# Sample attention on pairs of sequences: one 128-row softmax chain laid into the next pair's transposes and compress steps

## The chip, the cores and the metric

The kernel runs on one core of a Trainium2 chip. TensorE (PE) multiplies, VectorE (DVE), ScalarE (ACT) and GpSimd (POOL) work on rows, and SyncE (SP) issues DMAs; each engine takes its own instructions in order, and semaphores tie them together. The metric is the device time of one execution in microseconds (us). The profiled execution is one such run with the hardware profiler on.

## The reference, cut to what matters

A decoder layer is computed for 1,024 prompt tokens and for 8 sample sequences of 8 new tokens each. A sample sequence has 4,096 past tokens in 32 pages, which a page table places in the cache. Its attention has three branches:

```
k_cmp = rms_norm(compress(full[:, :, 0], ...)); v_cmp = compress(full[:, :, 1], ...)
o_cmp, p_cmp = attend_dense(q, k_cmp, v_cmp, ...)          # 255 compressed blocks
idx = select_blocks(p_cmp.sum(axis=2), qpos, n_sel)        # best 16 of 65 blocks of 64 keys
o_sel = sel_attend(q, qpos, idx, kb, vb, rel_bias)         # softmax over the chosen blocks
o_win, _ = attend_dense(q, window keys, window values, ...)  # the last 512 tokens
o_c = g[0] * o_cmp + g[1] * o_sel + g[2] * o_win
```

A cache row holds, for two KV heads of 64, the raw key and value (for compress), the selected-branch key and its value: 4 x 128 floats, 2 KB a token, 256 KB a page. The choice of blocks is a mask on scores over all 4,096 keys, so every page is read in full.

## The kernel before, in words

`build_program` runs stages one after the other, with a barrier between them: projections, the HGRN branch, attention rows, bias strips, then `sample_attention_stage` (the stage that changes), prompt compress (`pc_`), prompt attention, S5, and the trunk. Nothing of another stage overlaps this one.

In the stage a *unit* is two pages (256 tokens), 16 units a sequence. R = 64 rows (8 heads x 8 new tokens). SP loads whole pages into `pages`, which holds one sequence (L496 to L511): for each page it reads the page number from `table` in SBUF with `value_load` (L501), and issues one DMA of 256 KB (L510). Before the first page of a unit it waits until the unit's old content was transposed, paired and its values were copied. POOL regroups the raw columns (`paired`, L524) and copies the values out of the page (`vals`, L533). PE transposes four raw and two key blocks of a unit (L643, L646), ACT copies both from PSUM. For a sequence, PE then multiplies the compress weights (32 steps of 510 columns, L660), the queries with the window keys and with eight pieces of 512 keys (L653), and works through the softmax chain: compressed keys and scores, window probabilities (L695 to L700), block scores, the mask and the maximum on DVE, the exponential on ACT (L611), 32 transposes of the scores (L724) and 32 value products (L732). The next sequence's 16 units are transposed in the gaps of this chain. A loop (`Fori`) runs seven sequences, and the eighth follows without a next one. ACT issues all other loads, among them 8 + 8 tiny ones a sequence (L584, L590), and at the start seven constants and 24 pieces of bias (L554 to L559).

Of the kernel before, what the change touches and what calls it, by code (L numbers as in the profile page):

```python
# [420 lines left out]
def sample_attention_stage(nc, cache, page_table, win_cache, heads_t, qkv, tok, strips, w1_in, w2_in, pe_in,  # L421
# [5 lines left out]
    NU = PAST // 256  # L427
    NPG = PAST // 128
    NS = PAST // 64 + 1
    R = NH * ST  # L430
    KEYS = PAST + ST
    with ExitStack() as ctx:
# [3 lines left out]
        pages = sb("pages", [P, NU, 2, 512])  # L436
        paired = sb("paired", [P, 4, 4, 2, HD])
        vals = sb("vals", [P, NU, 2, P])
        raw_t = sb("raw_t", [P, 4, 8, NU * 16])
        keys_t = sb("keys_t", [P, KEYS])  # L440
        scores = sb("scores", [R, KEYS])
        near_bias = sb("near_bias", [R, 256 + ST])
        probs_t = sb("probs_t", [P, 2 * NU + 1, R])
# [4 lines left out]
        hid = sb("hid", [P, 2, 2, NB])  # L448
        k_norm = sb("k_norm", [P, HD])
        cmp_kv = sb("cmp_kv", [P, 2, 2, P])  # L450
        cmp_sq = sb("cmp_sq", [P, 2, P])
        cmp_ssq = sb("cmp_ssq", [P, 4])
        cmp_kt = sb("cmp_kt", [P, NB])
        cmp_s = sb("cmp_s", [R, NB])
        cmp_bias = sb("cmp_bias", [R, NB])
        cmp_pt = sb("cmp_pt", [P, 2, R])
# [4 lines left out]
        blk_rep = sb("blk_rep", [R, NS])  # L461
        top = sb("top", [R, 16])
        mask = sb("mask", [R, NS])
        win = sb("win", [P, 4, 256])
        win_kt = sb("win_kt", [P, WINDOW + ST])
        win_s = sb("win_s", [R, WINDOW + ST])
        win_bias = sb("win_bias", [R, WINDOW + ST])
        win_pt = sb("win_pt", [P, 5, R])
        new_v = sb("new_v", [ST, 2, P])
        q_diag = sb("q_diag", [P, R])  # L470
        near = sb("near", [R, 264])
        gates = sb("gates", [R, 3])
        cols = sb("cols", [R, 16])
        out_rows = sb("out_rows", [R, HD])
        out_cols = sb("out_cols", [HD, R])
        table = sb("table", [1, SB * NPG], I32)
        ps = ctx.enter_context(nc.psum_tensor("sa_ps", [P, 8, BANK], F32))
        names = ("const_in table_in bias_in zeroed bias_set pe_done hid_bias_set small_in win_in unit_in tr unit_copied val_copied "
                 "hid_mm gelu_done sel_mm sel_biased out2_mm var_set root kv_set kt_tr kt_copied cs_mm cs_neg cs_exp cs_norm cpt_tr cpt_copied "
                 "oc_mm blk_copied rep_mm sel_neg sel_exp spt_tr spt_copied os_mm wk_tr wk_copied ws_mm ws_neg ws_exp wpt_tr wpt_copied ow_mm "  # L480
                 "gate_exp out_set ot_tr ot_copied out_stored out_free passed oc_copied new_pt_copied pairs_set").split()
        ahead = "ot_copied cs_mm ws_mm ow_mm os_mm out_set out_free spt_copied wpt_copied".split()

        ahead_by = {"tr": 2 * NU, "pairs_set": NU, "val_copied": NU}
        S = {n: new_sem("sa_" + n, ahead_by.get(n, 1 if n in ahead else 0)) for n in names}
        unit_in = [sem(f"unit_in{u}") for u in range(NU)]
        block = ctx.enter_context(nc.Block())
        U_KEYS, U_NORM = 2, 4
        NPT = 5
        strip_q = lambda w, q, lo, n: strips[w, :, lo - q:lo - q + n]  # L490
        cmp_far = 192
        mn = ctx.enter_context(nc.allow_non_contiguous_dma(reason="small strided tables, once"))

        @block.sync
        def _(sp):
            sp.dma_start(table[:], page_table).then_inc(S["table_in"], 16)  # L496
            sp.wait_ge(S["table_in"], 16)
            with sp.Fori(0, SB) as b:
                for u in range(NU):
                    for j in range(2):  # L500
                        page = sp.value_load(table[0:1, bass.ds(b * NPG + (2 * u + j), 1)], min_val=0, max_val=cache.shape[0] - 1)  # L501
                        if j == 0:

                            sp.wait_ge(S["tr"], b * (2 * NU) + (2 * u + 2))
                            sp.sem_inc(S["passed"], 1)
                            sp.wait_ge(S["pairs_set"], b * NU + (u + 1))
                            sp.sem_inc(S["passed"], 1)
                            sp.wait_ge(S["val_copied"], b * NU + (u + 1))
                            sp.sem_inc(S["passed"], 1)
                        sp.dma_start(pages[64 * j:64 * j + 64, u].rearrange("p t c -> p (t c)"),  # L510
                                     cache[page].rearrange("(p t) c -> p (t c)", t=2)).then_inc(unit_in[u], 16)  # L511

        @block.gpsimd
        def _(pool):
            pool.memset(q_diag[:], 0.0).then_inc(S["zeroed"], 1)
            pool.wait_ge(S["zeroed"], 1)

            def pair(b, d, u):

                pool.wait_ge(unit_in[u], b * 32 + (32 * d + 32))  # L520

                pool.wait_ge(S["tr"], b * (2 * NU) + (2 * NU * (d + 1) + 2 * u - 7))
                pool.sem_inc(S["passed"], 1)
                pool.tensor_copy(paired[:, u % 4], pages[:, u, :, 0:256].rearrange("p t (s d) -> p s t d", d=HD)).then_inc(S["pairs_set"], 1)  # L524

            def sequence(b, more):

                pool.wait_ge(S["os_mm"], b + 1)
                pool.sem_inc(S["passed"], 1)
                for u in range(NU):  # L530
                    pool.wait_ge(unit_in[u], b * 32 + 32)
                    pool.sem_inc(S["passed"], 1)
                    pool.tensor_copy(vals[:, u], pages[:, u, :, 384:512]).then_inc(S["val_copied"], 1)  # L533
                if more:
                    for u in range(NU):
                        pair(b, 1, u)
                pool.wait_ge(S["ot_copied"], b + 2)
                pool.sem_inc(S["passed"], 1)
                pool.dma_start(out_t[:, bass.ds(b * ST + TP, ST)].rearrange("(h d) q -> d h q", d=HD), out_cols[:].rearrange("d (h q) -> d h q", q=ST)).then_inc(S["out_stored"], 16)
                pool.wait_ge(S["out_stored"], b * 16 + 16)  # L540
                pool.sem_inc(S["out_free"], 1)

            for u in range(NU):
                pair(0, 0, u)
            with pool.Fori(0, SB - 1) as b:
                sequence(b, True)
            sequence(SB - 1, False)

        @block.scalar
        def _(act):  # L550
            n_const = 0
            for dst, src in ((w1[:], w1_in), (w2[:], w2_in), (pe_cols[:], pe_in), (k_norm[:], qk_norm[1:2, :].to_broadcast([P, HD])),
                             (overlap[:], overlap_in), (rep[:], rep_in), (ident[:], ident_in)):
                act.dma_start(dst, src).then_inc(S["const_in"], 16)  # L554
            for q in range(ST):
                act.dma_start(near[q:R:ST], strip_q(0, q, STRIP_AT - 256, 264)).then_inc(S["bias_in"], 16)
                act.dma_start(win_bias[q:R:ST], strip_q(1, q, STRIP_AT - WINDOW, WINDOW + ST)).then_inc(S["bias_in"], 16)
                lo = STRIP_AT - (PAST - (CMP_LEN - 1)) + CMP_STRIDE * cmp_far - q
                act.dma_start(cmp_bias[q:R:ST, cmp_far:].unsqueeze(2), strips[0, :, lo:lo + CMP_STRIDE * (NB - cmp_far)].rearrange("h (i s) -> h i s", s=CMP_STRIDE)[:, :, 0:1]).then_inc(S["bias_in"], 16)  # L559
# [3 lines left out]
            def copy_units(b, d, first, last):  # L563

                for u in range(first, last):
                    A = 2 * (u % 2)
                    act.wait_ge(S["tr"], b * (2 * NU) + (2 * NU * (d + 1) + 2 * u + 1))
                    act.activation(raw_t[:, :, :, u * 16:(u + 1) * 16], ps[:, A, :].rearrange("p (s r i) -> p s r i", s=4, r=8), ACT.Copy)
                    act.wait_ge(S["tr"], b * (2 * NU) + (2 * NU * (d + 1) + 2 * u + 2))
                    act.activation(keys_t[:, u * 256:(u + 1) * 256], ps[:, A + 1, 0:256], ACT.Copy).then_inc(S["unit_copied"], 1)  # L570

            def sequence(b, more):

                act.wait_ge(S["cs_mm"], b + 1)
                act.wait_ge(S["ws_mm"], b + 1)
                act.wait_ge(S["ow_mm"], b + 1)
                act.wait_ge(S["os_mm"], b + 1)
                act.wait_ge(S["out_set"], b + 1)
                act.sem_inc(S["passed"], 1)
                at = b * ST + TP  # L580
                for g in range(NG):
# [21 lines left out]
                if more:  # L603
                    act.wait_ge(S["sel_mm"], b * 9 + 9)
                    copy_units(b, 1, 0, U_NORM)
# [1998 lines left out]
```

## Time before, and its profile

| what | time |
|---|---|
| median of 3 runs (lowest, highest) | 3907.52 us (3895.93, 3907.86) |
| the profiled execution | 3907.58 us |
| span of its trace, first to last instruction | 3905.9 us |
| PE busy in the span | 3297.4 us (84%) |
| first DMA of the stage that changes | at 1206.73 us |
| first DMA of the stage after it | at 1969.22 us |

All positions are microseconds from the start of the span. The stage takes 762.5 us of it. A matmul in f32 appears as two instructions. Matmuls are pipelined: of a group of n that starts at a and lasts d, the pitch is about (d - duration of one) / (n - 1).

### The profile page before, as it was taken

The page shows a single profiled execution, that of the slowest core. Times are in us where ns is not written, and L with a number is a line of the kernel's source. Part 1 is how long each engine was busy: PE and PEld are TensorE (multiplying, and loading weights), DVE is VectorE, ACT ScalarE, POOL GpSimd, SP SyncE. Part 2 cuts the span into 40 slices and gives each one's busy share as a digit, 9 for nine tenths or more (in the row PEclk, how much of TensorE's full clock was granted, in tenths as well). Part 3 has the DMA queues.
Part 4 walks back from the last instruction along what each step waited for, and adds up shares of the span by engine and source line. Part 5 has one row for each costly group of instructions (what it writes and reads, how often), then busy time and mean ns, then how long its engine had stood idle before and what let it go on. Part 6 is the DMA issues. An engine that isn't in the chain of part 4 may idle for free. (4 is left out here: it accounts for less than half of the span.)

```text
span 3905.9 us, 50019 instructions
## 1 busy us (share of the span) xinstructions
PE 3297.4 (84%) x18149; PEld 2925.4 (75%) x18149; DVE 1342.9 (34%) x3010; ACT 809.3 (21%) x1460; POOL 363.3 (9%) x482
## 2 busy tenths in 40 slices
PE   7999799999924888888758999537699799999999
PEld 6999799898923555555447878425499699999999
DVE  4111223334260223333315554693344422212221
ACT  3100101101001222233215454200222222101110
POOL 0011111111011222222100000000000200000000
PEclk9999888888756898888869897655799899999999
DMA  3222212202056344443030110110433111221122
GB/s 134 80 78 77 77 51 68 85 34 85 29 184 183 100 116 109 110 109 95 6 103 20 39 39 22 34 13 26 175 128 125 50 43 43 80 98 48 43 80 87
DMA packets 124248, 303.22 MB, mean 78 GB/s; under 512 B 37203, under 2 KB 61490, under 8 KB 122658
## 3 DMA queue, kind: packets, MB, share of 16 engines
q1 hardware_dynamic: 83066, 227.74, 19.3%
q0 software_dynamic: 15776, 56.93, 3.8%
q10 hardware_dynamic: 25232, 16.36, 1.5%
q8 instruction: 94, 1.54, 0.2%
q14 instruction: 80, 0.65, 0.1%
HBM read 233.49 MB, written 71.03 MB: 78 GB/s over the span
## 5 line engine op out<-in xcount | busy, mean ns | idle before, releaser
L2186 PE MATMUL tr_ps<-tr_act_in_r,tr_w_hi 128*128 128x364 f32 (+1 forms) x2496 | 487.2, 331 | 0.0
L2186 PEld LDWEIGHTS tr_ps<-tr_act_in_r,tr_w_hi 128*128 128x128 f32 x2496 | 428.5, 189 | 0.0
L2186 PE MATMUL tr_ps<-tr_wide_r,tr_w_hi 128*128 128x364 f32 (+1 forms) x1632 | 317.4, 330 | 0.0
L2186 PE MATMUL tr_ps<-tr_act_in_r,tr_w_r 128*128 128x364 f32 (+1 forms) x1248 | 278.9, 332 | 29.8 <-POOL tr_act_in_r L2167 22.4
L2186 PEld LDWEIGHTS tr_ps<-tr_wide_r,tr_w_hi 128*128 128x128 f32 x1632 | 279.0, 189 | 0.0
L54 PE MATMUL hg_ps<-tokens_hi,hg_gw_r 128*128 128x364 f32 (+1 forms) x576 | 226.8, 394 | 29.5 <-POOL hg_gw_r L1406 19.8
L2186 PEld LDWEIGHTS tr_ps<-tr_act_in_r,tr_w_r 128*128 128x128 f32 x1248 | 218.3, 190 | 32.9 <-issue 24.6
L660 PE MATMUL sa_ps<-sa_raw_t,sa_w 128*128 128x510 f32 x512 | 221.0, 592 | 3.6 <-issue 2.8
L55 PE MATMUL hg_ps<-tokens_r,hg_gw_hi 128*128 128x364 f32 (+1 forms) x576 | 219.9, 382 | 0.0
L2337 DVE TENSOR_TENSOR tr_w_r<-tr_w,tr_w_hi 128x1024 fp32r<-128x1024 f32 (+2 forms) x76 | 103.7, 1365 | 336.6 <-ACT tr_w_hi L2259 336.6
L56 PE MATMUL hg_ps<-tokens_hi,hg_gw_hi 128*128 128x364 f32 (+1 forms) x576 | 218.1, 379 | 0.0
L2186 PE MATMUL tr_ps<-tr_wide_r,tr_w_r 128*128 128x364 f32 (+1 forms) x816 | 181.0, 330 | 10.9 <-DVE tr_w_r L2337 10.9
L660 PEld LDWEIGHTS sa_ps<-sa_raw_t,sa_w 128*128 128x128 f32 x512 | 96.6, 190 | 122.6 <-issue 122.6
L2259 ACT ACTIVATE tr_w_hi<-tr_w 128x1024 fp32r<-128x1024 f32 (+2 forms) x76 | 89.1, 1173 | 373.5 <-DMA tr_w<-w_down_in 190.4
L54 PEld LDWEIGHTS hg_ps<-tokens_hi,hg_gw_r 128*128 128x128 f32 x576 | 135.0, 234 | 35.0 <-issue 23.2
L2186 PEld LDWEIGHTS tr_ps<-tr_wide_r,tr_w_r 128*128 128x128 f32 x816 | 142.1, 189 | 11.3 <-issue 11.3
L54 PE MATMUL np_ps<-np_wt_hi,tokens_r 128*128 128x388 f32 (+1 forms) x432 | 146.7, 340 | 1.2 <-issue 1.2
L55 PE MATMUL np_ps<-np_wt_r,tokens_hi 128*128 128x388 f32 (+1 forms) x432 | 146.8, 340 | 0.0
L56 PE MATMUL np_ps<-np_wt_hi,tokens_hi 128*128 128x388 f32 (+1 forms) x432 | 146.3, 339 | 0.0
L524 POOL COPY sa_paired<-sa_pages 128x512 f32<-128x512 f32 x128 | 104.1, 826 | 361.2 <-PE sa_ps L643 269.4
L1435 ACT ACTIVATE hg_g_stage<-hg_ps 128x364 f32<-128x364 f32 (+1 forms) x72 | 33.3, 471 | 487.2 <-PE hg_ps L56 487.2
L55 PEld LDWEIGHTS hg_ps<-tokens_r,hg_gw_hi 128*128 128x128 f32 x576 | 134.0, 233 | 0.0
(531 smaller groups left out, 5788.7 us busy)
## 6 DMA issues: line engine op xcount, KB each, us to landing
sa_pages<-cache_in SPq DMA_DIRECT2D x256, 256.0 KB, 3.6
tr_w<-w_gate_up_in SPq DMA_DIRECT2D x44, 512.0 KB, 3.6
proj_feat<-hg_g_stage POOLq DMA_DIRECT2D x24, 544.0 KB
tr_act_in<-proj_feat SPq DMA_DIRECT2D x24, 544.0 KB, 5.5
hg_gw<-w_gates_in SPq DMA_DIRECT2D x24, 512.0 KB
tr_w<-w_down_in SPq DMA_DIRECT2D x16, 704.0 KB, 4.1
np_wt<-w_tok_in SPq DMA_DIRECT2D x6, 1552.0 KB, 7.0
proj_tok<-np_stage_t POOLq DMA_DIRECT2D x48, 194.0 KB, 2.2
```

What stands on the lines that cost most here:

```text
L54: pe.matmul(out, w_lo, x_hi, start=first, stop=False)
L55: pe.matmul(out, w_hi, x_lo, start=False, stop=False)
L56: return pe.matmul(out, w_hi, x_hi, start=False, stop=last)
L524: pool.tensor_copy(paired[:, u % 4], pages[:, u, :, 0:256].rearrange("p t (s d) -> p s t d", d=HD)).then_inc(S["pairs_set"], 1)
L660: last = pe.matmul(ps[:, 4 + s, 0:2 * NB], w1[:, s, j], raw_t[:, 2 * s:2 * s + 2, j % 8, j // 8:j // 8 + NB], start=(j == 0), stop=(j == 15))
L1435: act.activation(g_stage[:, s, a:z], ps[:, 5 + c, 0:z - a], ACT.Copy).then_inc(g_copied, 1)
L2186: last = pe.matmul(ps[:, 3 * bs + c, 0:z - a], wp, xp[:, k, a:z], start=(k == 0 and n == 0), stop=(k == len(tiles) - 1 and n == 2))
L2259: act.activation(w_hi[:, s, 0:n], w[:, s, 0:n], ACT.Copy).then_inc(w_hi_set, 1)
L2337: dve.tensor_tensor(w_lo[:, s, 0:n], w[:, s, 0:n], w_hi[:, s, 0:n], ALU.subtract).then_inc(w_split, 1)
```

## The change

`sample_attention_stage` is written anew; nothing else is touched.

- Two sequences share the 128 rows (H = 64 rows each, R = 128); softmax, mask, exponential and transposes of scores are done once for the pair. Products whose result has 64 rows are written to PSUM rows 0 to 63 for the one and 64 to 127 for the other sequence.
- Pages arrive in two parts: `rows_of_unit` brings the first 384 floats of each token into a ring of 7 units, `values_of_unit` the last 128 straight into `vals`, so that POOL copies no values. Each part reads the page number again. Rows wait until the unit 7 places earlier was transposed.
- All loads and stores of the steady state are on SP's queue, in one order written out by hand; the gates are 48 small DMAs, once.
- Compress runs in two halves of 32 steps (254 and 256 columns), and the pair's chain is laid between the next sequence's transposes and steps. The loops are unrolled.
- ACT issues the constants, the 24 pieces of bias and then the two halves of `rep`; PE waits for all eight constants.
- Sums with a maximum become one `tensor_tensor_reduce`; half of the score pieces and probabilities are copied by ACT, half by DVE; key copies go to DVE.

The diff, cut to its core:

```diff
-        pages = sb("pages", [P, NU, 2, 512])
+        pages = sb("pages", [P, RING, 2, 384])
-                for u in range(NU):
-                    for j in range(2):
-                        page = sp.value_load(table[0:1, bass.ds(b * NPG + (2 * u + j), 1)], ...)
--                        sp.dma_start(pages[64 * j:64 * j + 64, u].rearrange("p t c -> p (t c)"),
-                                     cache[page].rearrange("(p t) c -> p (t c)", t=2)).then_inc(unit_in[u], 16)
+            def page_of(b, u, j):
+                at = b * NPG + 2 * u + j
+                return sp.value_load(table[0:1, at:at + 1], min_val=0, max_val=cache.shape[0] - 1)
+            def rows_of_unit(U):
+                b, u = divmod(U, NU)
+                if U >= RING:
+                    sp.wait_ge(S["keys_tr"], U - RING + 1)
+                for j in range(2):
+                    sp.dma_start(pages[64 * j:64 * j + 64, U % RING],
+                                 cache[page_of(b, u, j)].rearrange("(p t) c -> p t c", t=2)[:, :, 0:384]).then_inc(unit_in[U % RING], 16)
+            def values_of_unit(b, u):
+                for j in range(2):
+                    sp.dma_start(vals[64 * j:64 * j + 64, b % 2, u],
+                                 cache[page_of(b, u, j)].rearrange("(p t) c -> p t c", t=2)[:, :, 384:512]).then_inc(S["vals_in"], 16)
+            for U in range(RING):
+                rows_of_unit(U)
...
+            for U in range(RING, SB * NU + HU):
+                if U < SB * NU:
+                    rows_of_unit(U)
+                for n in range(2 * (U - RING), 2 * (U - RING) + 2):
+                    if n < 3 * 2 * NH:
+                        gate_column(*divmod(n, 3))
...
+                p, i = divmod(U - (NU + HU), 2 * NU)
+                if i == 0 and p >= 1:
+                    sp.wait_ge(S["pv_mm"], 9 * p)
+                    new_values(p)
+                if p >= 0 and i < 24:
+                    for v in range(4 * i // 3, 4 * (i + 1) // 3):
+                        values_of_unit(2 * p + v % 2, v // 2)
+                if i == 4 and p >= 1:
+                    store(p - 1)
+                if i == 20 and 0 <= p < NP - 1:
+                    sp.wait_ge(S["ow_mm"], p + 1)
+                    window_rows(p + 1)
...
 @block.scalar
+            for s in range(2):
+                act.dma_start(rep[H * s:H * (s + 1), H * s:H * (s + 1)], rep_in).then_inc(S["const_in"], 16)
 @block.tensor
+            pe.wait_ge(S["const_in"], N_CONST)
+            def key_scores(p, n):
+                for s in range(2):
+                    done = pe.matmul(ps[H * s:H * (s + 1), n % 4, :], queries(2 * p + s), keys_t[:, s, n * BANK:(n + 1) * BANK], ...)
+            def value_products(p, m):
+                if m == 0:
+                    pe.wait_ge(S["vals_in"], 16 * 4 * NU * (p + 1))
+                for i in range(4):
+                    n = 4 * m + i
+                    for s in range(2):
+                        done = pe.matmul(ps[H * s:H * (s + 1), 6, 0:P], probs_t[:, n % 12, H * s:H * (s + 1)], vals[:, s, n // 2, n % 2], ...)
+            for p in range(NP):
+                b = 2 * p + 1
...
+                window_scores(p)
+                for n in range(32):
+                    compress_step(b, 1, n)
+                    if n % 4 == 1:
+                        key_scores(p, n // 4)
+                window_probs(p)
+                if p + 1 < NP:
...
+                    for n in range(32):
+                        compress_step(b + 1, 1, n)
+                        if n >= 6 and n % 3 == 0 and n < 30:
+                            turn_probs(p, n // 3 - 2)
+                        if n >= 10 and n % 3 == 1:
+                            value_products(p, n // 3 - 3)
+                else:
...
```

## Rows read from the trace of the kernel before

**Rows 1.** Busy time by stretch: the start, and the second sequence.
```profile
core 0: us, PE busy (x) PEld busy (x) DVE busy (x) ACT busy (x) POOL busy (x), PEclk, DMA share, GB/s
1208.00:1245.00 37.00, 14.16 (x66) 14.08 (x67) 0.00 (x0) 0.17 (x1) 2.45 (x4) 0.50 0.96 215
...
1353.70:1440.50 86.80, 71.37 (x333) 45.12 (x333) 27.71 (x69) 26.59 (x50) 19.90 (x33) 0.90 0.40 104
```

**Rows 2.** Timeline of PE, second sequence: start, length, line, shapes, count, [idle before].
```profile
1353.68 27.62 PE L660 MATMUL sa_ps<-sa_raw_t,sa_w 128*128 128x510 f32 x64 [0.51 <-issue]
...
1383.56 6.34 PE L653 MATMUL sa_ps<-sa_keys_t,sa_q_diag 128*64 128x512 f32 x14
...
1426.86 3.64 PE L724 MATMUL sa_ps<-sa_ident,sa_scores 64*128 64x64 f32 x32 [4.47 <-ACT sa_scores L611]
...
1430.54 8.24 PE L732 MATMUL sa_ps<-sa_vals,sa_probs_t 128*64 128x128 f32 x64
```

**Rows 3.** Instructions of L501 (page number), SP: count, ns min/median/max.
```profile
L501 SPq FUSED_REGOPS  x504: 37/152/183, 1208.7 to 1845.0; - x168
L501 SPq TENSOR_LOAD <-sa_table x256: 263/267/496, 1208.1 to 1844.7; - x128
L501 SPq SEQ_ASSERT  x256: 18/18/37, 1208.9 to 1845.2; - x128
```

**Rows 4.** Instructions of L510 (page DMA), SP: count, ns min/median/max.
```profile
L510 SPq FUSED_REGOPS  x256: 37/37/48, 1209.4 to 1845.3; - x128
L510 SPq MOVE sa_pages<-cache_in x256: 29/29/38, 1209.5 to 1845.4; - x128
L510 SPq DMA_DIRECT2D sa_pages<-cache_in x256: 468/469/541, 1209.5 to 1845.5; - x128
```

**Rows 5.** Timeline of SP: two pages of one unit, then a stretch of eleven.
```profile
1212.62 1.78 SPq L510 DMA_DIRECT2D sa_pages<-cache_in  x2
...
1274.95 15.43 SPq L510 DMA_DIRECT2D sa_pages<-cache_in  x11
```

**Rows 6.** DMA issues of other shapes, one line each: ns min/median/max.
```profile
L2105 SPq DMA_DIRECT2D tr_w<-w_gate_up_in x44: 333/333/340, 3057.3 to 3741.9; - x44
...
L905 SPq DMA_DIRECT2D pc_raw<-proj_tok x4: 595/608/640, 1969.2 to 1971.2; - x4
...
L590 ACTq DMA_DIRECT2D sa_gates<-proj_tok x64: 284/291/385, 1271.1 to 1891.5; - x64
```

**Rows 7.** DMA issues of the stage: count, KB each, median us to landing.
```profile
sa_pages<-cache_in SPq DMA_DIRECT2D x256, 256.0 KB, 3.6
```

**Rows 8.** Timeline of all engines at the stage's start.
```profile
1221.66 13.81 PE L627 MATMUL sa_ps<-sa_pe_cols,sa_w 128*128 128x1 f32 x64 [22.18 <-DMA sa_ident<-ident_in]
...
1243.25 0.78 ACTq L559 DMA_DIRECT2D sa_cmp_bias<-strips  x1
...
1244.65 1.11 PE L643 MATMUL sa_ps<-sa_ident,sa_paired 128*128 128x128 f32 x4 [9.18 <-ACT sa_hid_bias L561]
```

**Rows 9.** Timeline of PE: 64-row products, one half and alternating halves.
```profile
1310.50 1.97 PE L699 MATMUL sa_ps<-sa_win,sa_win_pt 128*64 128x128 f32 x8 [0.95 <-DVE sa_win_pt L810]
...
2576.20 2.99 PE L1796 MATMUL ss_ps<-ss_u,ss_w_t 128*64 128x136 f32 x24
```

**Rows 10.** Busy time in these two stretches, columns as in rows 1.
```profile
1310.50:1312.40 1.90, 1.90 (x9) 1.57 (x9) 0.00 (x0) 0.00 (x0) 0.00 (x0) 0.50 0.60 160
2576.20:2579.20 3.00, 2.98 (x25) 2.56 (x24) 2.90 (x3) 1.87 (x2) 0.00 (x0) 0.50 0.87 87
```

**Rows 11.** Timeline: the last sequence's chain, PE, and the next stage's first DMA.
```profile
1918.62 1.99 PE L682 MATMUL sa_ps<-sa_w,sa_hid 128*128 128x64 f32 x16
...
1949.71 3.64 PE L724 MATMUL sa_ps<-sa_ident,sa_scores 64*128 64x64 f32 x32 [15.27 <-ACT sa_scores L611]
...
1953.39 9.61 PE L732 MATMUL sa_ps<-sa_vals,sa_probs_t 128*64 128x128 f32 x64
...
1969.22 2.59 SPq L905 DMA_DIRECT2D pc_raw<-proj_tok  x4
```

More of the change, by code:

```diff
@@ L470, in sample_attention_stage @@
[L470 to L475, printed above, removed]
+        win_pt = sb("win_pt", [P, 4, R])
+        win_new = sb("win_new", [ST, R])
+        new_v = sb("new_v", [ST, 2, 2, P])
+        new_k = sb("new_k", [P, 2, SB * ST])
+        q_diag = sb("q_diag", [P, SB, NH, ST])
+        gates = sb("gates", [R, NP, 3])
@@ L513, in _ @@
+            p, i0 = NP - 1, SB * NU + HU - (NU + HU) - 2 * NU * (NP - 1)
+            for i in range(i0, 24):
+                for v in range(4 * i // 3, 4 * (i + 1) // 3):
+                    values_of_unit(2 * p + v % 2, v // 2)
+            store(NP - 1)
+            for n in range(2):
+                sp.wait_ge(out_stored[n], 64 * NP // 2)
         @block.gpsimd
         def _(pool):
+            pool.memset(rep[:], 0.0).then_inc(S["zeroed"], 1)
             pool.memset(q_diag[:], 0.0).then_inc(S["zeroed"], 1)
-            pool.wait_ge(S["zeroed"], 1)
@@ L518, in pair @@
[L518 to L547, printed above, removed]
+            pool.memset(hid[:, :, :, NB:NB + 1], 0.0).then_inc(S["zeroed"], 1)
+            for U in range(SB * NU):
+                pool.wait_ge(unit_in[U % RING], 32 * (U // RING + 1))
+                if U >= 3:
+                    pool.wait_ge(S["raw_tr"], U - 2)
+                pool.tensor_copy(paired[:, U % 3], pages[:, U % RING, :, 0:256].rearrange("p t (s d) -> p s t d", d=HD)).then_inc(S["paired_set"], 1)
@@ L616, in _, with rows_out @@
-            copy_units(0, 0, 0, NU)
-            act.wait_ge(S["zeroed"], 1)
-            with act.Fori(0, SB - 1) as b:
-                sequence(b, True)
-            sequence(SB - 1, False)
+            act.wait_ge(S["hid_bias_set"], 1)
+            def rows_out(b, half):
+                for u in range(HU * half, HU * half + HU):
+                    U = b * NU + u
+                    act.wait_ge(S["raw_tr"], U + 1)
+                    act.activation(raw_t[:, :, :, u * 16:(u + 1) * 16], ps[:, U % 2, :].rearrange("p (s r i) -> p s r i", s=4, r=8), ACT.Copy).then_inc(S["raw_copied"], 1)
@@ new lines, in gelu, with biased @@
+            def gelu(b):
+                if b:
+                    act.wait_ge(S["out2_mm"], b)
+                for kv in range(2):
+                    act.wait_ge(S["hid_mm"], 2 * b + kv + 1)
+                    act.activation(hid[:, kv, :, 0:NB], ps[:, 4 + kv, :].rearrange("p (g i) -> p g i", g=2)[:, :, 0:NB], ACT.Gelu_apprx_tanh, bias=hid_bias[:, kv:kv + 1]).then_inc(S["gelu_done"], 1)
+            def biased(p, n):
+                act.wait_ge(S["sel_mm"], 8 * p + n + 1)
+                act.activation(scores[:, n * BANK:(n + 1) * BANK], ps[:, n % 4, :], ACT.Identity, bias=near[:, 0:1]).then_inc(S["sel_biased_a"], 1)
@@ new lines, in exp_piece, with probs_out @@
+            def exp_piece(p, n):
+                c = cols[:, 12 + n:13 + n]
+                s = scores[:, n * 1024:(n + 1) * 1024] if n < 4 else scores[:, PAST:KEYS]
+                act.activation(s, s, ACT.Exp, bias=cols[:, 4:5], accum_out=c).then_inc(S["sel_exp"], 1)
+            def probs_out(p, m):
+                act.wait_ge(S["spt_tr"], 8 * p + m + 1)
+                if m >= 3:
+                    act.wait_ge(S["pv_mm"], 9 * p + m - 2)
+                act.activation(probs_t[:, 4 * (m % 3):4 * (m % 3) + 4].rearrange("p a r -> p (a r)"), ps[:, m % 4, :], ACT.Copy).then_inc(S["spt_copied_a"], 1)
@@ L741, in _, with turn_unit @@
-            transpose_units(0, 0, 0, NU)
-            with pe.Fori(0, SB - 1) as b:
-                sequence(b, True)
-            sequence(SB - 1, False)
+            def turn_unit(b, u):
+                U = b * NU + u
+                V = U // 2
+                pe.wait_ge(unit_in[U % RING], 32 * (U // RING + 1))
+                pe.wait_ge(S["paired_set"], U + 1)
+                if U >= 2:
+                    pe.wait_ge(S["raw_copied"], U - 1)
+                for sg in range(4):
+                    done = pe.transpose(ps[:, U % 2, sg * P:(sg + 1) * P].rearrange("p (r i) -> p i r", r=8), paired[:, U % 3, sg].rearrange("p t d -> p (t d)"), ident[:])
+                done.then_inc(S["raw_tr"], 1)
+                if U % 2 == 0 and V >= 2:
+                    pe.wait_ge(S["keys_copied"], V - 1)
+                for t in range(2):
+                    at = 256 * (U % 2) + t * P
+                    done = pe.transpose(ps[:, 2 + V % 2, at:at + P], pages[:, U % RING, t, 256:384], ident[:])
+                done.then_inc(S["keys_tr"], 1)
@@ new lines, in compressed_out @@
+            def compressed_out(b):
+                pe.wait_ge(S["gelu_done"], 2 * b + 2)
+                if b % 2 == 0 and b:
+                    pe.wait_ge(S["out_set"], b // 2)
+                if b % 2:
+                    pe.wait_ge(S["wpt_copied"], b // 2 + 1)
+                for kv in range(2):
+                    for c in range(2):
+                        for g in range(2):
+                            at = ((kv * 2 + c) * 2 + g) * HD
+                            done = pe.matmul(ps[:, 6, at:at + HD], hid[:, kv, g, c * P:(c + 1) * P], w2[:, kv], start=True, stop=True)
+                done.then_inc(S["out2_mm"], 1)
@@ new lines, in window_keys, with window_scores @@
+            def window_keys(p, s):
+                pe.wait_ge(S["win_in"], 32 * (p + 1))
+                if s == 0 and p:
+                    pe.wait_ge(S["ot_copied"], p)
+                if s == 1:
+                    pe.wait_ge(S["kv_copied"], 2 * p + 1)
+                for a in range(4):
+                    done = pe.transpose(ps[:, 7 - s, a * P:(a + 1) * P], win[:, s, a, 0:P], ident[:])
+                done.then_inc(S["wk_tr"], 1)
+            def window_scores(p):
+                pe.wait_ge(S["wk_copied"], 2 * p + 2)
+                if p == 0:
+                    pe.wait_ge(S["small_in"], N_SMALL)
+                for s in range(2):
+                    b = 2 * p + s
+                    pe.matmul(ps[H * s:H * (s + 1), 7, :], queries(b), win_kt[:, s], start=True, stop=True)
+                    for k in range(2):
+                        done = pe.matmul(ps[H * s:H * (s + 1), 6, ST * k:ST * (k + 1)], queries(b), new_k[:, k, b * ST:(b + 1) * ST], start=True, stop=True)
+                done.then_inc(S["ws_mm"], 1)
@@ new lines, in turn_new_probs @@
+            def turn_new_probs(p):
+                pe.wait_ge(S["sel_exp"], 5 * p + 5)
+                pe.wait_ge(S["oc_read"], p + 1)
+                pe.transpose(ps[0:ST, 7, 0:P], scores[:, PAST:KEYS], ident[:]).then_inc(S["new_pt_tr"], 1)
+            def value_products(p, m):
+                pe.wait_ge(S["spt_copied_v"] if m % 2 else S["spt_copied_a"], 4 * p + m // 2 + 1)
+                if m == 0:
+                    pe.wait_ge(S["vals_in"], 16 * 4 * NU * (p + 1))
+                for i in range(4):
+                    n = 4 * m + i
+                    for s in range(2):
+                        done = pe.matmul(ps[H * s:H * (s + 1), 6, 0:P], probs_t[:, n % 12, H * s:H * (s + 1)], vals[:, s, n // 2, n % 2], start=(n == 0), stop=False)
+                done.then_inc(S["pv_mm"], 1)
@@ new lines, in new_value_products, with turn_out @@
+            def new_value_products(p):
+                pe.wait_ge(S["new_pt_copied"], p + 1)
+                for s in range(2):
+                    done = pe.matmul(ps[H * s:H * (s + 1), 6, 0:P], probs_new[:, H * s:H * (s + 1)], new_v[:, s, 0], start=False, stop=True)
+                done.then_inc(S["pv_mm"], 1)
+            def turn_out(p):
+                pe.wait_ge(S["out_set"], p + 1)
+                pe.transpose(ps[:, 7, 0:P], out_rows[:], ident[:]).then_inc(S["ot_tr"], 1)
+            for half in range(2):
+                for u in range(HU):
+                    turn_unit(0, HU * half + u)
+                compress_begin(0, half)
+                for n in range(32):
+                    compress_step(0, half, n)
@@ L782, in _ @@
+                    last.then_inc(S["sel_biased_v"], 1)
+                if more:
+                    keys_out(b + 1, 0)
+                dve.wait_ge(S["ws_exp"], p + 1)
+                dve.reciprocal(cols[:, 8:9], cols[:, 1:2])
                 dve.drain()
-                for c, m in ((0, P), (1, NB - P)):
-                    dve.tensor_tensor(cmp_sq[0:m, c], cmp_kv[0:m, 0, c], cmp_kv[0:m, 0, c], ALU.mult)
+                dve.tensor_tensor(cols[:, 8:9], cols[:, 8:9], gates[:, p, 2:3], ALU.mult)
@@ L838, in _ @@
                     dve.drain()
-                dve.tensor_scalar(mask[:], blk_rep[:], -1.0, NEG, ALU.is_gt, ALU.mult)
+                dve.tensor_scalar(mask[:], blk[:], -1.0, NEG, ALU.is_gt, ALU.mult)
+                dve.wait_ge(S["oc_mm"], p + 1)
+                dve.scalar_tensor_tensor(out=base[:], in0=ps[:, 7, 0:P], scalar=gates[:, p, 0:1], in1=base[:], op0=ALU.mult, op1=ALU.add).then_inc(S["oc_read"], 1)
+                if more:
+                    keys_out(b + 1, 6)
+                    keys_out(b + 1, 7)
@@ L844, in _ @@
                 dve.drain()
-                dve.tensor_reduce(cols[:, 6:7], scores[:], AX.X, ALU.max)
+                dve.tensor_reduce(cols[:, 6:7], cols[:, 18:21], AX.X, ALU.max)
                 dve.drain()
                 dve.tensor_scalar(cols[:, 4:5], cols[:, 6:7], -1.0, None, ALU.mult).then_inc(S["sel_neg"], 1)
-                for g in range(2):
-                    last = dve.tensor_scalar(out_rows[32 * g:32 * g + 32], ps[32 * g:32 * g + 32, 4, 128 + HD * g:128 + HD * (g + 1)], gates[32 * g:32 * g + 32, 0:1], None, ALU.mult)
```

630 lines of the change are left out of this document (356 added, 274 removed).

## The prediction

> **What bounds the kernel now.** I read the busy time by stretch first, to see what the stage costs and who works in it; then PE's timeline for one sequence, for where PE waits; then SP's own instructions and DMA issues, because the new code moves nearly everything onto that queue.
>
> The stage runs from 1206.7 to 1969.2, and a sequence in its middle takes 86.8 us, of which PE is busy 71.4 at a granted clock of 0.90 [rows 1]. DVE, ACT and POOL are each busy under 28 us, so PE and its waits set the length. The largest PE pieces are compress (27.62), key scores (14 instructions in 6.34, a pitch of 0.44, so 7.1 for 16), the value products (8.24) and the score transposes (3.64, after an idle 4.47 for the exponential) [rows 2]. The remaining 15 us a sequence are waits of the softmax chain. In the last sequence nothing covers that chain: 31 us lie between its compressed products and its score transposes, 15.27 of them in one wait [rows 11].
>
> SP is not on that path: it needs 32 issues a sequence. But it is not cheap either. To issue one page it loads the page number (267 ns), checks it (152 and 18), forms the address (37 and 29) and issues (469): 0.97 us, and with the gaps between them two pages without a wait start 1.78 - 0.47 = 1.31 apart [rows 3 to 5]. Eleven pages with their waits go at 1.50 each [rows 5]. So 32 pages take about 48 of the 86.8 us.
>
> **The change, part by part.**
>
> *PE gets shorter.* 64-row products alternate between the two halves of PSUM rows. The trace has that pattern in another stage: 136 columns alternating have a pitch of (2.99 - 0.43)/23 = 0.111, while 128 columns into one half have (1.97 - 0.42)/7 = 0.221, both at a granted clock of 0.50, 1.2 GHz [rows 9, 10]. Key scores and value products thus halve (7.1 to 3.5 and 8.2 to 4.1 a sequence), and score transposes serve two sequences (3.6 to 1.8). PE's 71.4 become about 62. The waits of the chain lie between other work now. Compress has twice the instructions at half the columns; each instruction of 510 columns has (27.62 - 0.59)/63 = 0.429 against 0.425 of pure columns at 2.4 GHz, so 64 more of them cost under 1 us.
>
> *DVE, ACT, POOL.* The mask and maximum, the exponential and the copies serve two sequences; POOL loses the value copies. All were under 28 us of 86.8 [rows 1], and all gains here are hidden by SP, below.
>
> *SP gets longer, and this is the point.* Each page now takes two transfers, rows and values, and each loads its page number anew: 512 transfers for 256. One 37 ns operation and its gap, which form the loop's table address, fall away: 1.31 becomes 1.22 if the issue itself stays at 0.469. The trace shows no issue of the new shape (64 partitions, two pieces each). The bounds are 0.333 for 128 rows in one piece and 0.608 for two pieces a row [rows 6], so 1.09 to 1.36 a transfer. I take 1.27, near the row of the same tile and a little dearer for the second piece. A sequence then costs SP 64 x 1.27 = 81 plus 16 waits and some small DMAs, about 85, against PE's 62. SP becomes the bound. Moving bytes is not: 256 KB now leave every 1.31 to 1.50 us at a landing of 3.6 [rows 5, 7], and the new queue offers them at half that rate.
>
> A rule of the Trainium skill speaks against the change here. "DMA: Bandwidth & Descriptors", Latency and other measured facts, puts the floor of a load into a register at about 600 ns; by it a transfer would cost 0.33 more and the kernel would come to about 4045. The trace has 256 such loads at a median of 267 and none above 496 [rows 3], so the row decides and I give that case no chance of its own.
>
> *SP stands still at the start.* The ring has 7 units. SP issues those 14 transfers (18 us) and some 14 small ones (7), until about 1234, and then `rows_of_unit(7)` waits for PE's first unit; all later rows, values and gates are queued behind it. PE in turn waits for eight constants, two of them (`rep`) behind the 24 pieces of bias on ACT's queue. Today ACT's last bias issue is at 1243.25 [rows 8], while page loads keep the DMA engines 96% busy [rows 1]. With only 14 loads I expect it near 1236; the `rep` issues and landing give 1240, the bias product 13.8 [rows 8], so first transposes at 1254.3 (today 1244.65 [rows 8]; bounds 1249 and 1262) and SP free at 1255.6.
>
> *SP stands still between pairs.* The order has values with 24 of 32 units. After them come rows alone, and there SP runs ahead until the ring is full. From the issue of the even sequence's last unit: rows 2.6, four values 5.1, seven units at 2.64, together 26. Until PE takes the next unit: landing 4.9, pairing and copies 2, half of compress 14.3, 32 transposes 3.6, the pair's 128 value-product instructions 8.2 at half of 0.129, other products 0.5, a cold start 1.7, one unit 0.9, together 36. So 10 us, three times: 30.
>
> *The sum.* From 1255.6: 498 transfers x 1.27 = 632.5; 121 waits x 0.1 = 12 (an operation of some 20 to 40 ns and its gap, as in rows 3 and 4); 48 gate columns x 0.35 [rows 6] = 17; 12 stores x 0.65, 12 window and new-value loads x 0.45, 2 bias copies = 14; the standing 30. The last values are issued at 1961. They then need 2.3 to land; all of the last pair's value products wait for them, and with five pieces of transposes take 13.5 (10.5 at full clock, 19 at half). The last chain is there by then: the last rows are issued some 60 us before the last values (46 transfers), and landing, compress with key scores (24) and the 31 us chain [rows 11] take about as long. Scaling, turning and copying 2, four stores 4.4, barrier 1.9. The next stage's first DMA comes at 1985 instead of 1969.2 [rows 11]: 16 us later. The profiled execution took 3907.58, 0.06 above the median, so the forecast is 3924, 0.4% slower.
>
> **Rivals.**
>
> *The issue is cheap* (the other side). The sum hangs on the price of a transfer: 0.01 us of it is 4.6 us (498 less some 42 that lie in the standing time). At 1.235, an issue of 0.485, nothing changes; at the lower bound 1.09 the gain is 66 us, 3842. For it: 128-row issues at 0.333. Against: the same tile's 64-partition issue was never below 0.468 in 256 [rows 4], and the new one has more pieces.
>
> *PE sets the pace.* If page numbers cost SP next to nothing, PE's 62 and some 5 of waits a sequence from 1254 on, the open chain and the stores end the stage near 1831: 3770. It takes over only below 0.98 a transfer. Against: SP's operations are strictly one after the other in rows 3 to 5.
>
> *The halves don't run side by side.* If products laid between full-width steps keep the pitch of one half, the value products cost 8.2 more in each of the three standing times and at the end: 33 us, 3957. For it: in rows 9 nothing else lies between the halves, and in the new order full-width steps do. The Trainium skill, "TensorEngine Tiling (Array Packing)", Key Properties, says that tiles run in parallel but that a change of mode drains the engine. No row here shows such a change's price.
>
> *The issue is dear*, 0.608, is the upper end of the forecast: 1.36, 41 us more, 3965.
>
> **How the numbers follow.** The forecast (SP's queue sets the pace at 1.21 to 1.36) gets 0.58, a cheap issue 0.27, PE 0.05, halves apart 0.10. A difference under 0.3%, 12 us, cannot be told from no change; that is a price between 1.21 and 1.26: 0.18 of the forecast's chance and 0.02 of the cheap issue's, 0.20. Slower: the other 0.40 of the forecast's and the 0.10, 0.50. Faster: the rest, 0.30. The range 3865 to 3970 takes in the forecast's own (3912 to 3965), the halves' case and most of the cheap issue, and leaves out PE's case and the lower end of the cheap issue.
>
> **What would show it.** In the changed profile SP's DMA issues of rows and values should follow each other at about 1.27 us with hardly a pause, except from 1234 to about 1255 and for 10 us before each odd sequence; two transfers of one page number each, 512 loads in all. PE should idle before the units' transposes, waiting for page DMAs, at a granted clock below 0.90, with at most 62 of each 88 us busy. Key scores should have a pitch of about 0.22 and value products 0.065 at full clock. The stage should last about 779 us. The prediction is wrong if transfers start under 1.2 apart, if SP waits for PE through most of the stage, or if PE's idle time ends by ACT or DVE.

## The result, and the profile after

The changed kernel takes 3954.12 us (median of 4 runs, 3947.4 to 3962.25) against 3906.53 for the kernel before (3895.93 to 3907.86): a ratio of 1.0129, 95% interval 1.0103 to 1.0155. That is slower, as forecast, and inside the range of 3865 to 3970, but 30 us above the 3924 of the forecast.

From the stage's first DMA (the page table) to the next stage's first, the profiled execution takes 816.5 us, 1198.99 to 2015.49, against 762.5 before. That is 54 us more where 16 were forecast. The span grew by only 47, because the untouched stages ahead ended 7.7 us sooner in this execution. Below, stage lengths are taken in this way, each from one execution. Over the thirteen profiled executions the untouched stages ahead differ by 11 us (they end at 1196.1 to 1206.8) and those behind by 26 (1920.1 to 1946.2), so a stage difference of 10 us needs rows that show where it arises. Of the runs with the values on two queues and the small constants first, one took 7133.2 us, and it is left out of that version's median and ratio.

Two sequences, even and odd, by stretch, with the columns of [rows 1]:

```profile
1364.10:1463.60 99.50, 64.49 (x332) 45.41 (x331) 19.27 (x57) 21.98 (x36) 9.88 (x16) 0.81 0.36 102
1463.60:1552.20 88.60, 61.08 (x414) 49.83 (x414) 15.02 (x25) 20.59 (x35) 9.81 (x16) 0.83 0.31 89
```

PE has 9 us less to do a sequence than in [rows 1] (62.8 on the mean), and the sequence still takes 94 us instead of 86.8. DVE, ACT and POOL do less than before, and the DMA engines are busy a third of the time. So look at what PE waits for, over the stage (total us, times, longest):

```profile
PE sa_ps L708 <- DMA sa_pages<-cache_in: 210.5, 47, 9.2
PE sa_ps L696 <- DMA sa_rep<-rep_in: 38.8, 1, 38.8
PE sa_ps L836 <- ACT sa_scores L635: 15.5, 4, 7.7
```

Before, PE's waits in the same places were these:

```profile
PE sa_ps L724 <- ACT sa_scores L611: 48.0, 8, 15.3
...
PE sa_ps L643 <- POOL sa_paired L524: 14.1, 11, 1.7
...
PE sa_ps L643 <- DMA sa_pages<-cache_in: 2.1, 2, 1.2
```

The softmax chain's wait for the exponential alone was 48 us; now it is 15.5, and 210.5 us go to page rows that have not landed. They are late because they are issued late: the rows of a page land 3.1 us after their issue (median), where a whole page took 3.6 [rows 7]. SP's timeline in a steady stretch, and its issues (ns, min/median/max):

```profile
1401.53 1.83 SPq L517 DMA_DIRECT2D sa_pages<-cache_in  x2
1404.14 1.84 SPq L522 DMA_DIRECT2D sa_vals<-cache_in  x2
1406.76 1.83 SPq L517 DMA_DIRECT2D sa_pages<-cache_in  x2
1409.35 1.84 SPq L522 DMA_DIRECT2D sa_vals<-cache_in  x2
```
```profile
L510 SPq TENSOR_LOAD <-sa_table x512: 262/268/916, 1200.2 to 1990.1; - x171
...
L517 SPq DMA_DIRECT2D sa_pages<-cache_in x256: 537/537/765, 1201.2 to 1930.1; - x128
...
L522 SPq DMA_DIRECT2D sa_vals<-cache_in x256: 537/537/621, 1317.4 to 1990.8; - x128
...
L533 SPq DMA_DIRECT2D sa_gates<-proj_tok x48: 272/440/528, 1248.8 to 1360.2; - x48
```

A pair of transfers starts every 2.61 us, 1.305 each, without a pause, and the issue of the new shape takes 0.537 where one piece took 0.469 [rows 4]. SP's own waits for PE:

```profile
SPq L510 <- PE sa_ps L714: 58.2, 8, 16.1
```

These 58.2 us are one stretch of 16.1 at the start, three of 13.5 between pairs, and nothing else of note. Apart from them SP only issues, up to the last values; then it waits 18.8 us for the last chain.

### The profile page after: what moved, and what is told of

Its sections match the earlier page's. It is cut to its first block and busy times, and to the rows that moved or that the text cites. A ratio compares the mean times of both kernels' runs of the same rounds, so it can differ in the third digit from the quotient of the medians.

```text
span 3952.9 us, 49340 instructions
## 1 busy us (share of the span) xinstructions
PE 3218.5 (81%) x18481; PEld 2936.1 (74%) x18481; DVE 1265.1 (32%) x2760; ACT 766.5 (19%) x1341; POOL 290.6 (7%) x348
## 5 line engine op out<-in xcount | busy, mean ns | idle before, releaser
L708 PE MATMUL sa_ps<-sa_ident,sa_paired 128*128 128x128 f32 x512 | 99.8, 329 | 216.6 <-DMA sa_pages<-cache_in 210.5
L725 PE MATMUL sa_ps<-sa_raw_t,sa_w 128*128 128x256 f32 (+1 forms) x1024 | 256.9, 398 | 4.0 <-ACT sa_raw_t L619 4.0
L708 PEld LDWEIGHTS sa_ps<-sa_ident,sa_paired 128*128 128x128 f32 x512 | 69.9, 168 | 237.0 <-DMA sa_pages<-cache_in 227.4
L725 PEld LDWEIGHTS sa_ps<-sa_raw_t,sa_w 128*128 128x128 f32 x1024 | 193.0, 198 | 62.4 <-issue 30.7
L948 DVE COPY sa_keys_t<-sa_ps 128x512 f32<-128x512 f32 x64 | 44.2, 691 | 467.7 <-PE sa_ps L714 467.7
```

The costliest lines, as they stand in the source:

```text
L708: done = pe.transpose(ps[:, U % 2, sg * P:(sg + 1) * P].rearrange("p (r i) -> p i r", r=8), paired[:, U % 3, sg].rearrange("p t d -> p (t ...
L725: done = pe.matmul(ps[:, 4 + kv, :].rearrange("p (g i) -> p g i", g=2)[:, :, i0:i0 + ni], w1[:, kv, j], raw_t[:, 2 * kv:2 * kv + 2, j % 8, ...
L948: dve.tensor_copy(keys_t[:, b % 2, v * BANK:(v + 1) * BANK], ps[:, 2 + V % 2, :]).then_inc(S["keys_copied"], 1)
```

## The experiments

Edits are to the changed kernel unless the text says otherwise; a ratio is to the kernel before, with its 95% interval.

**Values without their page numbers.**

```
-    cache[page_of(b, u, j)].rearrange(...)[:, :, 384:512]
+    cache[b * NPG + 2 * u + j].rearrange(...)[:, :, 384:512]
```

> The value transfers take pages in a fixed order instead of looking their page numbers up, so the values are those of other pages; bytes, pieces, waits and order stay. SP's queue sets the pace (my theory): each of the 256 value transfers loses its load, check and address work and starts about 0.58 after the one before it (issue 0.54 and a gap) instead of 1.31, 187 us of SP's time in all. SP then needs some 121 us a pair, less than PE's 126 of work, so PE and its waits take over at about 140 to 145 a pair instead of 188: 150 us less over the stage, a time of 3800 (3770 to 3840), and the standing of SP grows. Rival, the small pieces of the transfers or their bytes set the pace: nothing changes, 3954 within 8. Rival, the chain's waits in PE's order set the pace: under 20 us less, 3935 to 3954.

One run: 3829.57, inside the expected 3770 to 3840; stage 689.5, 127 less of the 150 expected. Bytes, pieces and waits are as before, so the bytes rival is out. PE's wait for page rows and SP's timeline:

```profile
PE sa_ps L708 <- DMA sa_pages<-cache_in: 96.3, 27, 7.0
```
```profile
1401.00 1.86 SPq L517 DMA_DIRECT2D sa_pages<-cache_in  x2
1402.91 2.54 SPq L522 DMA_DIRECT2D sa_vals<-cache_in  x4
```

Value transfers now start 0.64 apart, not the 0.58 expected: an issue that follows another at once took 0.602 at the median. And PE still waits 96 us for page rows, whose own transfers kept their price.

**Gate columns left out.** The line that fetches them is removed, and their buffer zeroed.

> The 48 gate columns are not fetched (the buffer is set to zero, so the gates are wrong); nothing else changes. SP's queue sets the pace: 48 starts 0.577 apart fall away, 28 us, and everything behind them comes that much earlier: 3926 (3918 to 3934). If SP only bounds some stretches and PE or the chain the rest: under 10 us, 3944 to 3954.

3924.96, ratio 1.0065 (1.0041 to 1.0088); stage 788.1, 28.4 less. Each small issue on SP counts in full.

**The ring cut to 5 units** (`RING = 5`).

> The changed kernel with 5 units of page buffers instead of 7. SP's standing is the time in which the ring is full, so each of the four (at the start, and three between pairs) grows by what two units of rows cost SP, 4 x 1.31 = 5.2 us: 21 us more, 3975 (3968 to 3990), with PE's work unchanged. If the bound were the transfers' bytes, or PE and its chain: 3950 to 3958.

3974.98, ratio 1.0180 (1.0145 to 1.0214); stage 836.8, 20.3 more. SP's wait:

```profile
SPq L510 <- PE sa_ps L714: 80.4, 8, 20.9
```

It was 58.2 with a longest of 16.1. In the trace the three stretches between pairs grew from 13.5 each to between 18.5 and 18.8, and the one at the start from 16.1 to 20.9, so the standing is the full ring, as the prediction had it.

**The small constants first.** The two `rep` issues move ahead of the 24 bias pieces on ACT's queue.

> The changed kernel with the two small constants (rep) issued ahead of the 24 bias pieces on ACT's queue instead of behind them; all else stays. PE's start waits for them, and SP behind PE's first unit, so by my theory first transposes come at about 1228 instead of 1244, SP's 16 us at the start shrink to almost nothing, and all of SP's list comes that much earlier: 3938 (3930 to 3946). If the large weights, not the two small pieces, end PE's wait: 3950 to 3956.

3945.48, ratio 1.0088 (1.0058 to 1.0118). The interval overlaps that of the change, so by time alone this is unclear; the stage shrank to 797.9, 18.6 less. PE's and SP's timelines at the start:

```profile
1216.74 13.81 PE L696 MATMUL sa_ps<-sa_pe_cols,sa_w 128*128 128x1 f32 x64 [20.66 <-DMA sa_rep<-rep_in]
1231.16 1.11 PE L708 MATMUL sa_ps<-sa_ident,sa_paired 128*128 128x128 f32 x4 [0.60 <-ACT sa_hid_bias L612]
```
```profile
1232.82 0.29 SPq L528 DMA_DIRECT2D sa_new_v<-qkv_rows  x1
1234.12 1.94 SPq L517 DMA_DIRECT2D sa_pages<-cache_in  x2
```

First transposes come 27.9 us after the stage's start instead of 45.4, and SP goes on after 1 us where it stood 16.1; its three stretches between pairs stay at 13.5.

**One piece instead of two.**

```
-    cache[page_of(b, u, j)].rearrange("(p t) c -> p t c", t=2)[:, :, 384:512]
+    cache[page_of(b, u, j)].rearrange("(p t) c -> p (t c)", t=2)[:, 384:640]
```

> The changed kernel with each value transfer taking, per partition, one run of 256 numbers instead of two of 128 (the last 128 are another row's first, so the values are wrong); bytes, counts, page numbers and waits stay. It tests the price of the second piece: the issue should fall from 0.537 to the 0.469 of one piece, and some 228 of the 256 value transfers lie in stretches that SP bounds: 0.068 x 228 = 16 us less, 3938 (3930 to 3946). If the price of an issue doesn't hang on pieces, or doesn't bound: 3950 to 3957.

3941.27, ratio 1.0101 (1.0068 to 1.0135), again unclear by time alone; stage 805.9, 10.6 less. The issue's median fell from 0.537 to 0.487, and value transfers start 1.254 apart at the median instead of 1.307: 0.053 x 228 = 12 us. So the second piece costs about 0.05 of the 0.07 expected. The row transfers' issue, whose shape is unchanged, rose from 0.537 to 0.557 at the median, so its price does not hang on the shape alone.

**The kernel before, each page number loaded twice.** This asks whether SP had room before the change.

> The kernel before with each page number loaded twice, the first one unused: 256 loads more on SP, 0.7 to 0.75 us each, 24 us more a sequence. SP's work was 48 of 86.8 us a sequence, so it stays under the bound at 72: no change but the first pages, 16 units with 24 us more, of which PE waits at most 10 at the start; 3907 to 3915. If SP's queue already set the pace before the change: 180 us more, 4090.

3946.3, ratio 1.0130 (1.0088 to 1.0172). Both expectations miss: not the 8 us of a queue with room, nor the 180 of one that is the bound. PE's waits in this run:

```profile
PE sa_ps L644 <- POOL sa_paired L525: 44.5, 25, 3.4
...
PE sa_ps L644 <- DMA sa_pages<-cache_in: 24.7, 9, 3.9
```

In the kernel before the same two were 14.1 and 2.1, so 53 us of new waiting, less 9 that fell away at the start. PE's own busy time in the stage also grew by 12 us (599.4 to 611.2), at a granted clock of 0.82 instead of 0.85, and the stage by 51 (813.5). The SP timeline of the kernel before shows why half a queue's time free is not room:

```profile
1532.79 26.12 SPq L510 DMA_DIRECT2D sa_pages<-cache_in  x18
```

Pages go out in bursts, as buffers come free, at 1.5 us each with no slack inside the burst. There a dearer issue is late at once.

**Values on POOL's queue.** `values_of_unit` moves to POOL with its page numbers, one or two units' values behind each of 24 copies of paired rows.

> The value transfers, with their page numbers, go out on POOL's queue, four to every three units, instead of on SP's; bytes and pieces stay. SP's queue set the pace: SP now needs 64 transfers of 1.31 a pair, 84 us, and no longer bounds. POOL issues take 0.54 to 0.89 in other stages, its page numbers are not seen in any run yet; 64 at 1.5 to 2 us and 32 copies at 0.62 are 116 to 148 us a pair. PE and its waits then bound, at about 140 to 150 a pair: 3810 (3770 to 3860). Rival, bytes or pieces of the transfers set the pace: no gain, 3940 to 3970. Rival, POOL becomes the bound in SP's place because its copies stand behind its transfers: 3870 or more.

3819.01, ratio 0.9803 (0.9752 to 0.9853), inside the expected 3770 to 3860; stage 690.3. PE hardly waits for page rows any more (210.5 us before this edit), but for something new. PE's waits, then POOL and PE at one of them:

```profile
PE sa_ps L712 <- issue: 63.1, 37, 4.4
...
PE sa_ps L712 <- DMA sa_pages<-cache_in: 9.6, 3, 3.8
```
```profile
1496.83 0.60 POOL L584 DMA_DIRECT2D sa_vals<-cache_in  x1 [0.54 <-issue]
1497.98 0.60 POOL L584 DMA_DIRECT2D sa_vals<-cache_in  x1 [0.55 <-issue]
1498.57 0.62 POOL L592 COPY sa_paired<-sa_pages 128x512 f32<-128x512 f32 x1
```
```profile
1499.29 1.09 PE L712 MATMUL sa_ps<-sa_ident,sa_paired 128*128 128x128 f32 x4 [3.22 <-issue]
```

The Trainium skill, "DMA: Bandwidth & Descriptors", Issuing engines are not separate DMA queues, says that issuing on several engines saves only the sequencer's time, usually small beside the transfer. That it saves the sequencer's time is what these runs show. Small it is not here: a value transfer takes 1.305 us of SP and lands 2.2 us after its issue, and moving the 256 of them off SP took 126 us off a stage of 816.

PE's new wait is one that the view puts down to nothing. The trace shows its cause: each of the 37 waits ends 0.10 us after a copy of paired rows on POOL ends, as in the rows shown, and these copies stand behind transfers of 1.15 us each. Four further versions follow that up.

**Values on two queues**: POOL sends 48 of a pair's 64 in three blocks, SP 16.

> The values go out on two queues: 48 of a pair's 64 on POOL, in three blocks of 16 that start when POOL has filled its three buffers of paired rows (PE then has a compress step of 14 us or more ahead of it), and 16 on SP between the rows. SP then needs 80 x 1.31 = 105 us a pair and POOL 48 x 1.15 + 32 x 0.62 = 75. With all values on POOL, PE lost 63 us to POOL's copies that stood behind transfers, so if that was the new bound some 35 of them come back: 3785 (3765 to 3810). If PE's own order with the chain is the bound now, nothing: 3810 to 3825. If the blocks stop the copies for longer than the compress steps last: slower, 3830 or more.

3830.78, ratio 0.9799 (0.9761 to 0.9836); stage 689.9. The 3785 is missed, and there is no gain: the wait is now 78.2 us in 8 pieces, the longest 16.6, where a block begins right behind the previous pair's value products.

**The same with the small constants first.**

> Both edits together, values on two queues and the two small constants first: with SP and POOL off the path PE begins 16 us earlier and keeps that: 16 us under the run with the values on two queues alone, 3769 (3745 to 3795), below the kernel before by 3.5%. If the early start only makes SP's and POOL's queues wait elsewhere: the same as without it.

3821.24 (median of three runs), ratio 0.9777 (0.9726 to 0.9829); stage 680.0, 10 less of the 16 expected, and no time that can be told from the run without it. PE's wait for the constants fell by 16 us (38.5 to 22.7), but its waits for copies, page rows and the exponential grew by 4.

**The blocks eight units later** (`i in (8, 16, 24)` for `(0, 8, 16)`).

> As the run with the values on two queues and the small constants first, with POOL's three blocks of 16 transfers eight units later. There the first block of a pair began right after the previous pair's last value products, when PE turns units and wants paired rows: PE stood 16.6 us at that place, four times with 78 to 82 us in all. Eight units later each block starts with a compress step. If those waits were the bound, some 60 of the 80 us come back: 3765 (3745 to 3785). If PE then only waits elsewhere (pages, chain): 3800 to 3825.

3793.33, ratio 0.9717 (0.9690 to 0.9743): the best version with the next one, 2.8% under the kernel before; stage 656.2.

```profile
PE sa_ps L723 <- issue: 74.1, 7, 13.8
```

The wait's total hardly fell (81.8 to 74.1), though the stage lost 24 us; that expectation is missed. Page rows took 6 us less of waiting, and PE's own busy time fell by 11 (512.4 to 501.1), at a granted clock of 0.87 instead of 0.85. A block of 16 still outlasts a compress step: all 7 waits end 0.10 us after a copy on POOL ends.

**Blocks of 10, 20 and 10**, SP's share 24.

> As the run with POOL's blocks eight units later, with POOL's three blocks of a pair 10, 20 and 10 transfers long instead of 16 each, and SP's share 24 of 64 instead of 16. A block of 16 lasts 18.4 us and the two compress steps of 14 us don't cover it: PE stood 12 and 8 us there in each pair. Ten last 11.5 us; the block of 20, 23 us, lies under the compress step with the key scores, some 24 us. If that is what is left, up to 20 us a pair come back, some 50 over the stage: 3750 (3735 to 3780). SP at 88 x 1.31 = 115 us a pair still stays below PE. If SP or the chain takes over: 3785 to 3800.

3792.73, ratio 0.9723 (0.9686 to 0.9760); stage 657.6, no change, as expected for the case that SP takes over.

```profile
PE sa_ps L723 <- DMA sa_pages<-cache_in: 53.0, 22, 4.8
PE sa_ps L723 <- issue: 28.8, 9, 6.8
```

POOL's part fell from 74.1 to 28.8 and that for page rows rose from 15.2 to 53.0: eight transfers more a pair on SP gave back most of what POOL saved. The rest went into PE's own busy time, 12 us longer (513.6) at a granted clock of 0.86.

## Why the prediction was right, and 30 us short

*PE gets shorter: right.* 62 a sequence was forecast, 62.8 measured, at a granted clock of 0.81 to 0.83. The halves run side by side between full-width steps too, so that rival is out. PE's timeline at a granted clock of 1.00, steps (L725), score transposes (L836) and value products (L851):

```profile
1477.83 1.46 PE L725 MATMUL sa_ps<-sa_raw_t,sa_w 128*128 128x256 f32 x6
1479.13 0.60 PE L836 MATMUL sa_ps<-sa_ident,sa_scores 128*128 128x128 f32 x4
1479.57 0.60 PE L725 MATMUL sa_ps<-sa_raw_t,sa_w 128*128 128x256 f32 x2
1480.10 1.09 PE L851 MATMUL sa_ps<-sa_vals,sa_probs_t 128*64 128x128 f32 x16
1481.12 1.13 PE L725 MATMUL sa_ps<-sa_raw_t,sa_w 128*128 128x256 f32 x4
1482.09 0.60 PE L836 MATMUL sa_ps<-sa_ident,sa_scores 128*128 128x128 f32 x4
```

A value product has a pitch of (1.09 - 0.27)/15 = 0.055. The forecast's 0.065 "at full clock" was half of 0.129, which is 8.24/64 at a granted clock of 0.87. But a change between full-width steps and 64-row products has a price, which the forecast put at nothing. Six steps alone take 1.30 (1477.83 to 1479.13). Six steps with 16 value products between them take 2.52 (1479.57 to 1482.09), which leaves 1.22 for the products; by their pitch 16 take 0.87, so the change there and back costs 0.35. The two steps ahead of the products already show part of it: 0.53 from start to start, where two elsewhere take 0.43. Over the stage value products went from 74.6 to 35.7 us, key scores from 59.3 to 34.5, score transposes from 29.0 to 20.7.

*SP becomes the bound: right.* Taking 256 x (1.305 - 0.644) = 169 us of its work away without touching a byte gave 127 back; taking 28 away gave 28; a shorter ring cost what two units of rows cost. Rival "PE sets the pace" needed less than 0.98 a transfer, "the issue is cheap" less than 1.235; it is 1.305. The dear issue, 1.36, is out too.

*The sizes, which is where it was short.* The stage is 38 us longer than the sum. Three terms were mis-sized and make 37:

- a transfer 1.305 instead of 1.27: 0.035 x 456 = 16. Of this, the issue's 0.537 instead of 0.52 is 0.017; the rest lies in the gaps between SP's operations.
- a gate column 0.577 from start to start, instead of 0.35: 48 x 0.227 = 11. The 0.35 came from another engine's 0.291 issue [rows 6]; on SP the first of two takes 0.51 to 0.53, the second mostly 0.27, and the page-number load behind the second 0.50 to 0.68 instead of 0.27 (no issue is near the median of 0.44).
- standing between pairs 13.5 instead of 10: 3 x 3.5 = 10. SP's run ahead was as forecast, 25.6 against 26; PE came 3 us later than the 36. It waited 2.4 to 2.8 for the exponential, which the sum did not have, and the eight groups of value products took 8 x 1.22 = 9.8 instead of 8.2; the other terms came out up to 1 us shorter.

The start and the end were within 3 us. First transposes came 45.4 us after the stage's start (47.6 forecast), SP stood until 47.0 (48.9). The end, PE and SP:

```profile
1993.77 2.82 PE L836 MATMUL sa_ps<-sa_ident,sa_scores 128*128 128x128 f32 x12 [7.71 <-ACT sa_scores L635]
1996.52 1.98 PE L851 MATMUL sa_ps<-sa_vals,sa_probs_t 128*64 128x128 f32 x16
```
```profile
1985.63 5.74 SPq L522 DMA_DIRECT2D sa_vals<-cache_in  x5
2010.18 2.60 SPq L544 DMA_DIRECT2D sample_attn_t<-sa_out_cols  x4
2015.49 2.58 SPq L1137 DMA_DIRECT2D pc_raw<-proj_tok  x4
```

From the last values' issue, 1990.84, to the next stage 24.7 passed (24.1 forecast). But "the last chain is there by then" failed by 3 us: the last values landed at 1993.2 (2.3 after their issue, as forecast), while the score transposes, after 7.71 us of waiting for the exponential, ran to 1996.5 and released the first value products. A faster SP tail alone would have gained nothing here.

*One premise was too kind.* That SP was "not on that path" before the change was read from 48 busy of 86.8 us. The run with double loads shows that 24 us more of SP work a sequence already cost 43 us of the kernel's time. It did not enter the sum.

What stays open: what the stage would take without the waits that are left in the best version, for POOL's copies and for SP's rows. The last version moved them from one to the other without changing the time, and no run took them away from both.

## What to carry to other kernels

Count the instructions of a queue, not its bytes: splitting one 256 KB transfer into 192 and 64 KB moved the same bytes and cost a page-number load, an address and an issue once more, 1.3 us of an engine that does one thing at a time. When an order is made denser on the busiest engine, price every queue at its new load in the stretch where it must deliver; a mean share of busy time hides bursts. The gain in PE's work was real and appeared as time, 2.0 to 2.8%, only after the new transfers had been spread over two queues.

## What the runs showed of the hardware

- One DMA issue on SP took, at the median, 0.537 us for 64 partitions of two pieces and 0.469 to 0.487 for 64 partitions of one piece; the two-piece issue with fixed addresses, one behind another, 0.602. An issue's time does not hold its whole price: of two issues of 4-byte columns in a row the second mostly took 0.27, and the page-number load behind it 0.50 to 0.68 instead of 0.27. Without the 48 of them the stage was 28.4 us shorter, 0.59 each.
- A transfer with its page number starts every 1.305 us on SP and every 1.15 on POOL.
- A change from full-width steps to 64-row products in alternating halves and back cost PE 0.35 us at a granted clock of 1.00.
- PE's granted clock, a mean of its levels 0.50 (1.2 GHz) and 1.00 (2.4 GHz), was lower where PE waited more. Over the stage it was 0.78 in the changed kernel, with 210 us of waiting for page rows, 0.83 with 96 us (values without their page numbers) and 0.87 in the version with the blocks eight units later. PE's same 3,060 instructions were busy for 528, 515 and 501 us.
